# A Trainium2 decoder layer: the attention stage's scores, key selection and softmax in another order, and some of its side work in other stages

### What does this kernel compute?

```python
mod = c_act @ w_ada[l] + b_ada[l]
sh1, sc1, gt1, sh2, sc2, gt2 = [m[:, None, :] for m in jnp.split(mod, 6, axis=-1)]
...
q_lat = _rmsnorm(pq, q_norm)
q = (q_lat @ w_q_up).reshape(B, S, N_ATT_HEADS, ATT_HEAD)
q_abs = jnp.einsum('bshd,hdc->bshc', q, w_uk)
c_lat = _rmsnorm(pkv, kv_norm)
iq = (q_lat @ idx_w_q).reshape(B, S, IDX_HEADS, IDX_DIM)
...
s_idx = jnp.einsum('bqhd,bsd->bqhs', iqb.astype(f32), k_idx_f) * idx_scale
score = jnp.einsum('bqh,bqhs->bqs', iwb.astype(f32), jax.nn.relu(s_idx))
score = jnp.where(causal[None], score, NEG_INF)
_, sel = lax.top_k(score, topk)          # topk = 128
c_sel = gather(c_f, sel)
logits = jnp.einsum('bqhc,bqkc->bqhk', qa.astype(f32), c_sel) * att_scale
logits = logits - slopes[None, None, :, None] * dist.astype(f32)[:, :, None, :]
p = jax.nn.softmax(logits, axis=-1)
return jnp.einsum('bqhk,bqkc->bqhc', p, c_sel)
```

### What does the change do?

The attention stage computes the index scores of tile 3 first, then selects keys of tile 3 while it adds the scores of tiles 2 and 1, selects for tile 2 while the softmax units of tiles 0 and 3 run, and for tile 1 while units of tiles 3 and 2 run; the softmax order is 0, 3, 2, 1. The two norms' roots stand on 32 rows each of one tile, are inverted by one instruction and spread over the partitions by two matmuls. The head projections go between the index scores on TensorE. The copy of the values moves from VectorE to ScalarE, and the softmax sums divide once for each tile. Of the conditioning weights the first four pieces are loaded in the projection stage, eight are used in the attention stage and eight in the decay stage, and the load of `w_out` follows them there. The zeros are stored in the scan.

```diff
+        sh.rows_in, sh.rows_used = [sem(f"mod_rows_in{n}") for n in range(4)], sem("mod_rows_used")
+        sh.rows_ring = sh.w_out[:, :, :].rearrange("p a n -> p (a n)").rearrange("p (r n) -> p r n", r=4)
+
+        def load_rows(eng, n):
+            g, c = divmod(n, KC)
+            if n >= 4:
+                eng.wait_ge(sh.rows_used, n - 3)
+            eng.dma_start(sh.rows_ring[:, n % 4, :], io["w_ada"][0, c * P:(c + 1) * P, 2 * D * (g + 1):2 * D * (g + 2)]).then_inc(sh.rows_in[n % 4], 16)
+
+        sh.load_rows = load_rows
...
+            sp.wait_ge(ada_used, N_G)
+            for n in range(4):
+                sh.load_rows(sp, n)
...
-    UNITS = [(i, h) for i in range(NT) for h in range(HEADS)]
+    ORDER = (0, 3, 2, 1)
+    UNITS = [(i, h) for i in ORDER for h in range(HEADS)]
...
-        iqT = q_abs[:, NPAIR:2 * NPAIR, :]
+        iqT = sh.cat[:, :, 0:D_GROUP]
...
-        zeros_ready, y_zeroed = sem("zeros_ready"), sem("y_zeroed")
-        zeros = sh.cat[0:C, 0:2, 0:D_GROUP]
...
-        idx_units = [(i, h) for i in range(1, NT) for h in range(HEADS)]
+        idx_units = [(i, h) for i in (3, 2, 1) for h in range(HEADS)]
...
+        q_steps = [("q", 0), ("q", 1)] + [("a", h) for h in range(4)] + [("q", 2), ("q", 3)] + [("a", h) for h in range(4, 8)]
...
+            for n in range(4, KC + 4):
+                sh.load_rows(sp, n)
+            sp.wait_ge(aw_in, 64)
+            sp.wait_ge(mod_bias_in, 16)
...
+            def rows_piece(n):
+                pe.wait_ge(sh.rows_in[n % 4], 16 * (n // 4 + 1))
+                for q in range(4):
+                    last = pe.matmul(bank[5][32 * q:32 * q + 32, :], sh.c_wide[:, n, :], sh.rows_ring[:, n % 4, q * 512:(q + 1) * 512], start=False, stop=(n == KC - 1))
+                last.then_inc(sh.rows_used, 1)
...
+            pe.matmul(bank[0][0:32, :], ones[:, 0:32], sq[:, 0, :], start=True, stop=False)
+            pe.matmul(bank[0][0:32, :], ones[:, 0:32], sq[:, 1, :], start=False, stop=True).then_inc(summed, 1)
...
+            pe.matmul(bank[0][32:64, :], ones[:, 0:32], sq[:, 2, :], start=True, stop=True).then_inc(summed, 1)
...
+            pe.wait_ge(mod_bias_in, 16)
+            for q in range(4):
+                pe.matmul(bank[5][32 * q:32 * q + 32, :], ones[0:1, 0:32], sh.modb[0:1, q * 512:(q + 1) * 512], start=True, stop=False)
+            for n in range(2):
+                rows_piece(n)
+            pe.wait_ge(rinv_ready, 1)
+            pe.matmul(bank[1][:, :], ones[0:1, :], root[0:1, 0, :], start=True, stop=True).then_inc(spread_done, 1)
+            pe.matmul(bank[7][:, :], ones[32:33, :], root[32:33, 0, :], start=True, stop=True).then_inc(spread_done, 1)
...
+            pe.wait_ge(lat_ready, 2)
+            for n in range(NPAIR):
+                if n == 1:
+                    pe.wait_ge(lat_ready, 3)
+                if n >= 2:
+                    pe.wait_ge(iq_copied, n - 1)
+                for k in range(2):
+                    last = pe.matmul(bank[6 + n % 2][:, :], wi[:, k, n * P:(n + 1) * P], q_lat[:, k, :], start=(k == 0), stop=(k == 1))
+                last.then_inc(iq_done, 1)
...
+            pe.wait_ge(iq_copied, NPAIR)
             pe.wait_ge(ik_ready, 2)
-            for n, (i, h) in enumerate(idx_units):
-                b = bank[idx_banks[n % 4]]
-                if n >= 4:
-                    pe.wait_ge(relu_ready, n - 3)
-                k = (i + 1) * P
-                pe.matmul(b[:, 0:k], iqT[half(h), h // 2, i * P:(i + 1) * P], ik[half(h), 0:k], start=True, stop=True).then_inc(idx_done, 1)
...
-            for h in range(HEADS):
-                b = bank[h % 2]
-                if h >= 2:
-                    pe.wait_ge(qa_copied, h - 1)
-                pe.matmul(b[:, :], wuk[half(h), h // 2, :], qT[half(h), h // 2, :], start=True, stop=True).then_inc(qa_done, 1)
+            for n in range(HEADS):
+                index_scores(n)
+            pe.wait_ge(c_copied, 1)
+            for n in range(HEADS, len(idx_units)):
+                index_scores(n)
+                step = n - HEADS
+                if step < len(q_steps):
+                    kind, x = q_steps[step]
+                    b = bank[step % 2]
+                    if step >= 2:
+                        pe.wait_ge(q_copied, step - 1)
+                    if kind == "q":
+                        pe.matmul(b[:, :], wq[:, 0, x * P:(x + 1) * P], q_lat[:, 0, :], start=True, stop=False)
+                        pe.matmul(b[:, :], wq[:, 1, x * P:(x + 1) * P], q_lat[:, 1, :], start=False, stop=True).then_inc(q_done, 1)
+                    else:
+                        pe.matmul(b[:, :], wuk[half(x), x // 2, :], qT[half(x), x // 2, :], start=True, stop=True).then_inc(q_done, 1)
+                if step >= 10:
+                    rows_piece(step - 8)
+            pe.wait_ge(mod_taken, 1)
+            pe.wait_ge(q_copied, len(q_steps))
+            for q in range(4):
+                if q >= 2:
+                    pe.wait_ge(mod_copied, q - 1)
+                pe.matmul(bank[q % 2][:, :], ones[32 * q:32 * q + 1, :], mod_part[32 * q:32 * q + 1, 0, :], start=True, stop=True).then_inc(mod_spread, 1)
+            pe.wait_ge(mod_copied, 4)
+            pe.wait_ge(iw_ready, 1)
...
-            act.activation(root[:, 0, :], bank[0][:, :], ACT.Sqrt, bias=eps[:, 0:1], scale=1.0 / Q_LORA).then_inc(rooted, 1)
+            act.activation(root[0:32, 0, :], bank[0][0:32, :], ACT.Sqrt, bias=eps[0:32, 0:1], scale=1.0 / Q_LORA).then_inc(rooted, 1)
...
-            act.activation(root[:, 1, :], bank[1][:, :], ACT.Sqrt, bias=eps[:, 0:1], scale=1.0 / KV_LORA).then_inc(rooted, 1)
+            act.activation(root[32:64, 0, :], bank[0][32:64, :], ACT.Sqrt, bias=eps[32:64, 0:1], scale=1.0 / KV_LORA).then_inc(rooted, 1)
...
-            for n in range(2 * NPAIR):
-                act.wait_ge(q_done, n + 1)
-                dst = qT if n < NPAIR else iqT
...
-            for h in range(HEADS):
-                act.wait_ge(qa_done, h + 1)
-                act.mul(q_abs[:, h, :], bank[h % 2][:, :], SCALE / SLOPES[h]).then_inc(qa_copied, 1)
-            for g in range(2):
-                act.wait_ge(ada_used, KC * (g + 1))
-                act.copy(mod_part[:, g, :], bank[4 + g][:, :]).then_inc(mod_taken, 1)
-            for k in range(8):
-                act.wait_ge(mod_spread, k + 1)
-                act.copy(sh.modb[:, k * 512:(k + 1) * 512], bank[6 + k % 2][:, :]).then_inc(mod_copied, 1)
+                step = n - HEADS
+                if 0 <= step < len(q_steps):
+                    kind, x = q_steps[step]
+                    act.wait_ge(q_done, step + 1)
+                    if kind == "q":
+                        act.copy(qT[:, x, :], bank[step % 2][:, :]).then_inc(q_copied, 1)
+                    else:
+                        act.mul(q_abs[:, x, :], bank[step % 2][:, :], SCALE / SLOPES[x]).then_inc(q_copied, 1)
+            act.wait_ge(sh.rows_used, KC)
+            act.copy(mod_part[:, 0, :], bank[5][:, :]).then_inc(mod_taken, 1)
+            for q in range(4):
+                act.wait_ge(mod_spread, q + 1)
+                act.copy(sh.modb[:, q * 512:(q + 1) * 512], bank[q % 2][:, :]).then_inc(mod_copied, 1)
...
+                if u >= 2:
+                    w = u - 2
+                    act.wait_ge(pv_done, w + 1)
+                    if w >= 2:
+                        act.wait_ge(o_done, w - 1)
+                    act.copy(o_lat[:, w % 2, :], bank[4 + w % 2][:, 0:P]).then_inc(olat_ready, 1)
...
+            v.wait_ge(rooted, 2)
+            v.reciprocal(root[0:64, 0, :], root[0:64, 0, :]).then_inc(rinv_ready, 1)
+            v.wait_ge(spread_done, 1)
             for n in range(2):
-                v.wait_ge(rooted, n + 1)
-                v.reciprocal(root[:, n, :], root[:, n, :]).then_inc(rinv_ready, 1)
-            v.wait_ge(rinv_ready, 2)
-            for n in range(2):
-                v.scalar_tensor_tensor(q_lat[:, n, :], sh.pT[:, Q0 + n, :], sh.col("mla_q_norm", n), root[:, 0, :], ALU.mult, ALU.mult).then_inc(lat_ready, 1)
-            v.scalar_tensor_tensor(c_lat[:, :], sh.pT[:, KV0, :], sh.col("mla_kv_norm", 0), root[:, 1, :], ALU.mult, ALU.mult).then_inc(lat_ready, 1)
+                v.scalar_tensor_tensor(q_lat[:, n, :], sh.pT[:, Q0 + n, :], sh.col("mla_q_norm", n), bank[1][:, :], ALU.mult, ALU.mult).then_inc(lat_ready, 1)
+            v.wait_ge(spread_done, 2)
+            v.scalar_tensor_tensor(c_lat[:, :], sh.pT[:, KV0, :], sh.col("mla_kv_norm", 0), bank[7][:, :], ALU.mult, ALU.mult).then_inc(lat_ready, 1)
...
-            for n, (i, h) in enumerate(idx_units):
...
+            def choose(i, r):
+                k = (i + 1) * P
+                if r:
+                    v.wait_ge(replaced[i], r)
+                v.max(best[:, i, :], score[:, i, 0:k]).then_inc(found_max[i], 1)
+                v.wait_ge(found_max[i], r + 1)
+                v.match_replace(score[:, i, 0:k], best[:, i, :], score[:, i, 0:k], TAKEN).then_inc(replaced[i], 1)
...
```

(161 more changed lines are left out.)

59 lines of the change are left out of this document (18 added, 41 removed).

### Where does the old version spend its time?

How to read it: one execution, slowest core, us unless ns; L and a number is a source line. 1 busy time by engine, 2 the same in 40 slices (tenths; PEclk the granted TensorE clock), 3 DMA queues, 4 the chain that set the end, 5 groups by cost and what they waited for, 6 DMA issues and landing times. The chain is left out here.

```text
span 1803.4 us, 22324 instructions
## 1 busy us (share of the span) xinstructions
PE 1602.3 (89%) x9049; PEld 793.4 (44%) x9049; DVE 589.9 (33%) x1206; ACT 252.0 (14%) x477; POOL 125.1 (7%) x115
## 2 busy tenths in 40 slices
PE   2998879528888959999989999999999999999994
PEld 2784227327775534334323334444444444334331
DVE  5224866394445756202111211021021021112114
ACT  1322325413322110000000000000000000000000
POOL 1340000001110000000000000000000000000003
PEclk9998859759978969999999999999999999999998
DMA  8223189300004347998899799999999999998896
GB/s 334 69 67 129 70 342 211 83 35 3 3 3 147 132 163 241 408 413 323 352 412 413 314 397 413 424 415 402 418 377 373 420 375 370 423 406 349 360 386 263
DMA packets 98142, 506.67 MB, mean 281 GB/s; under 512 B 12487, under 2 KB 22388, under 8 KB 46388
## 3 DMA queue, kind: packets, MB, share of 16 engines
q1 hardware_dynamic: 80566, 466.65, 66.2%
q0 software_dynamic: 5808, 20.45, 3.2%
q10 hardware_dynamic: 11664, 18.12, 2.8%
HBM read 472.94 MB, written 32.24 MB: 280 GB/s over the span
## 5 line engine op out<-in xcount | busy, mean ns | idle before, releaser
L1691 PE MATMUL ps_big<-w_gu_raw,xT_big 128*128 128x512 f32 x704 | 310.5, 598 | 0.1
L1696 PE MATMUL ps_small<-w_gu_raw,xT_small 128*64 128x512 f32 x1088 | 242.3, 596 | 3.5 <-DMA w_gu_raw<-w_gu_dram 3.5
L1691 PEld LDWEIGHTS ps_big<-w_gu_raw,xT_big 128*128 128x128 f32 x704 | 132.4, 191 | 164.4 <-issue 162.5
L1702 PE MATMUL ps_y<-w_out_sb,hT_big 128*128 128x512 f32 x352 | 156.3, 597 | 0.0
L1696 PEld LDWEIGHTS ps_small<-w_gu_raw,xT_small 128*64 128x64 f32 x1088 | 74.6, 137 | 149.6 <-issue 138.3
L1709 PE MATMUL ps_y<-w_out_sb,hT_small 128*64 128x512 f32 x544 | 122.4, 602 | 2.3 <-DMA w_out_sb<-w_dn_dram 2.2
L1935 DVE COPY hT_small<-ps_small 128x512 f32<-128x512 f32 x17 | 11.8, 691 | 289.6 <-PE ps_small L1686 289.6
L1696 PE MATMUL ps_big<-w_gu_raw,xT_big 128*64 128x512 f32 x448 | 99.7, 596 | 0.9 <-DMA w_gu_raw<-w_gu_dram 0.9
L1702 PEld LDWEIGHTS ps_y<-w_out_sb,hT_big 128*128 128x128 f32 x352 | 65.1, 190 | 78.0 <-issue 77.7
L1956 DVE TENSOR_SCALAR cat_tm<-ps_small 128x512 f32<-128x512 f32 x17 | 11.8, 692 | 255.9 <-PE ps_small L1696 255.9
L1862 ACT ACTIVATE cat_tm<-cat_tm 128x1024 f32<-128x1024 f32 (+1 forms) x18 | 16.0, 891 | 556.6 <-DVE cat_tm L1943 556.6
(11 more groups left out here) (399 smaller groups left out, 1982.4 us busy)
## 6 DMA issues: line engine op xcount, KB each, us to landing
w_gu_raw<-w_gu_dram SPq DMA_DIRECT2D x256, 1024.0 KB, 12.8
w_out_sb<-w_dn_dram SPq DMA_DIRECT2D x128, 1024.0 KB, 13.4
w_out_sb<-w_ada_dram SPq DMA_DIRECT2D x16, 1024.0 KB, 8.6
y_dram<-cat_tm SPq DMA_DIRECT2D x56, 256.0 KB, 4.8
w_out_sb<-w_ada_dram SPq DMA_DIRECT2D x16, 512.0 KB, 10.5
y_dram<-modb ACTq DMA_DIRECT2D x11, 512.0 KB, 7.8
w_in_sb<-w_in_dram ACTq DMA_DIRECT2D x5, 1024.0 KB, 5.1
y_dram<-y_small ACTq DMA_DIRECT2D x34, 128.0 KB, 7.1
```

What stands on the lines that cost most here:

```text
L1691: last = pe.matmul(ps[:, q, :], xT[:, n, :], wg[n][:, q * 512:(q + 1) * 512], start=False, stop=(n == NG - 1))
L1696: last = pe.matmul(ps[HB * (q % 2):HB * (q % 2) + HB, q // 2, :], xT[:, n, 0:HB], wg[n][:, q * 512:(q + 1) * 512], start=False, stop=(n == ...
L1702: last = pe.matmul(ps_y[:, q, :], hT[:, (2 * n + k) * P:(2 * n + k + 1) * P], wd[:, n, k, q * 512:(q + 1) * 512], start=False, stop=(n == ...
```

### How long did it take before?

| what | before |
|---|---|
| time, median of 3 runs | 1800.84 us (1799.94 to 1807.91) |
| profiled execution: its own time | 1805.17 us |
| its span | 1803.4 us |
| TensorE busy, VectorE busy | 1602.3 us (89%), 589.9 us (33%) |
| from 158 to 252 us: TensorE, VectorE, ScalarE busy | 70.82, 80.85, 22.65 us |
| from 252 to 310 us: TensorE, VectorE, ScalarE busy | 54.86, 31.98, 31.37 us |

### What was predicted before the run?

The attention stage was taken as a chain through VectorE; start 6, middle 23 and end 11, less 2 given back in the decay stage, make 38 us. Forecast 1763 us, between 1750 and 1779 in 8 of 10 cases.

### What happened to the run time?

The edit saved 2.4% of the run time.

The changed kernel took 1759.47 us (median of 4 runs, 1755.75 to 1763.8) against 1801.63 us before: a ratio of 0.9761, 95% interval 0.9728 to 0.9793, 42 us less. A stage is measured from its first DMA issue to that of the next stage.

The account below looks back on a forecast made before the run.

Parts of the forecast that it names:

- The start: Attention stage ahead of the first index score: one reciprocal and four projections less, two spreads and two row pieces more; about 6 us gained.
- From first score to last division: Middle of the attention stage: softmax of one tile runs in the selection of the next; 137 us become 114, 23 less.
- The loss from selecting one tile at a time: Key selection on VectorE: overlap of three independent tiles is lost, about 12 us, estimated as 0.12 us on 96 dependent steps.
- The price of a dependent step: Key selection on VectorE: each of 96 dependent steps was estimated to cost 0.12 us.
- The score adds: Middle of the attention stage: scores put at about 17 us of VectorE's own 89 us.
- VectorE's waits for TensorE: Middle of the attention stage: TensorE's pace on the wide tile and the last eight units with their drain add 13 us.
- The wait at the stage's end: Attention stage after its last division: 10.8 us for the zero rows' stores goes whole, transfer engines being almost empty in the scan.
- The decay stage: Eight row pieces and four spreads move there, behind the bonus matmuls on TensorE; 2 us charged as given back.
- The sum: Whole kernel: 6 + 23 + 11 - 2 = 38 us gained, giving 1763 us.
- The strongest way to the other side: Selection steps paying whole latency cost 30 us more, row pieces holding ScalarE's decays 15 in the decay stage; near 1810 us.

### Why was the prediction right, and the step that failed?

The measured cause: the change takes 49 us out of the attention stage, and what does it is softmax running beneath the key selection, with TensorE free for it. Both halves are needed. Without stores behind it the old attention stage takes 167.0 us, of which the shorter start alone would take 7. From these 160, the new order with all sixteen row pieces still in the stage reaches 155.2 us, the moved pieces with the old order 153.2 us, and both together 132.4 us: 5 and 7 us one by one, 28 together (worked out, as no run has the old stage with its shorter start alone). Each put back alone costs the changed kernel much: the old order 17.9 us (1777.3), the later row pieces 24.1 us (1783.6). A third part, the copies on ScalarE and the four divisions, is in all of these and was not put back alone. In the old order it shortens softmax by nothing (59.4 us with it, 58.3 without), since TensorE is busy for 56 us of it; what it is worth where VectorE is the busier engine is open.

- **The start, 6 us forecast** as 3.3 for a reciprocal and 7 for four projections, less 4 for two row pieces and two spreads. It measured 7.0. The reciprocal ended 4.5 us earlier in the stage, but the latent queries then waited 5.0 us for the pieces and the spreads, 3.0 us of it behind the pieces alone. So that half gave nothing. The projections gave 6.5 us, and 1.6 came as four small matmuls no longer stand ahead of them.
- **From first score to last division, 137 us forecast to become 114.** It became 105.8. The mechanism was as said; three sizes were off, all to the same side. The loss from selecting one tile at a time was put at 12 us, as 0.12 us on 96 steps, and measured 7.9 (55.4 us of selection against 47.5). The price of a dependent step was right, but only 55 steps came to pay it, since behind most `match_replace` stands an add or a softmax unit that needs nothing of it. The score adds took 14.0 us in place of 17. VectorE's waits for TensorE were put at 13 us and were 10.3 (7.1 for logits, 3.2 for the last division).
- **The wait at the stage's end, 11 us forecast to go whole because the transfer engines are almost empty in the scan.** This step failed, and it is the largest miss. The wait went, 10.79 us to 0.33, but not the time: with the stores moved alone the old kernel took 1803.0 us against 1800.5, since its scan grew from 172.7 to 185.5 us. With the stores kept in the attention stage but earlier in the queue it took 1794.0 against 1800.7, so some 7 us of the 11 were to be had, though not by the move. And the changed kernel does not need the move: with the stores put back it took 1756.3 and 1756.6 us. Idle transfer engines said nothing about what else in the scan the stores would meet.
- **The decay stage, 2 us given back.** It was 2.1 us longer, but hardly by the pieces: without them the stage of the otherwise changed kernel took 61.6 us too, and 1.7 us of it arise ahead of them, as VectorE's third bonus product starts 25.7 us into the stage where it started after 24.1. ScalarE waited 21.4 us for the row pieces and was through with them at 335.75 us, 1.3 us before VectorE freed the buffer of its next decays at 337.06. The other 0.4 us are theirs: ScalarE's last copies of the rows end at 344.98, VectorE's last instruction at 344.60. So the pieces were only just hidden.
- **The sum.** 38 us were forecast and 42 measured, 1763 against 1759.5 us. That it comes so close is in part luck, two errors against each other: about 9 us too little for the middle, and up to 11 too much for the stores. The strongest way to the other side, selection steps at their whole latency and ScalarE held up in the decay stage, did not come.

### What carries over to other kernels?

To hide one chain behind another, look at every engine that both need: here the order on VectorE brought 5 us while TensorE was still busy with the row pieces, and 21 us once it was free. When one chain is cut into the gaps of another, count the steps that will really stand next to the one they wait for, not all of them. A wait at the end of a stage is not yet time of the kernel. Move its cause alone and time the whole: it may cost as much where it lands, and an earlier place in the same queue may be the cheaper cure.

### What did the runs show of the hardware that was not expected?

In the four kernels with the zeros' stores in the scan, TensorE has there two or three gaps of 0.9 to 1.8 us put down to issue, with no wait behind them; in the four without, the waits of the scan list none. The DMA view of a 24 us stretch of the changed kernel's scan shows who shares the 16 transfer engines, the queue that carries instructions among them:

```profile
DMA packets 1551, 5.12 MB, mean 213 GB/s; under 512 B 313, under 2 KB 313, under 8 KB 1547
...
q1 hardware_dynamic: 1547, 5.06, 97.3%
q8 instruction: 4, 0.07, 1.0%
```

That instructions come late behind such stores would explain the gaps; it was not isolated. What speaks for it: each of the gaps over 0.5 us, eleven in the four kernels, begins 0.5 to 1.7 us after the start of a packet of that queue, and such packets start some 6 us apart. Against it: the packets themselves last 0.9 to 1.4 us in every kernel, with the stores or without. The gaps come to some 3.5 us of the 12.8 by which the old kernel's scan grew.

TensorE's granted clock moved between its two levels, 1.2 and 2.4 GHz, in the scan of every kernel. The scan's mean ran from 0.80 to 0.88 of full speed for the same 3472 matmuls. Without the stores in it the scan took 172.5 us at 0.87, 172.7 at 0.86, 173.4 at 0.84 and 175.0 at 0.83; with them 171.1 at 0.88, 175.0 at 0.84, 175.5 at 0.87 and 185.5 at 0.80. The code of the scan differs in these kernels by the stores and the clearing of their source alone, so what stands upstream shifts its time by some microseconds, and a stage's gain in one profile is not yet a term of the kernel's median.
